# Input-projection tiles spread between the V units of a hybrid attention and state-space layer

## The diff under test

The 24 tiles of q, ga (attention gate) and gs (state-space gate) are now dealt out three ahead of each V unit, reading x directly and not a copy of its own rows. Their sums alternate between banks 6 and 7, V's turned tiles share banks 4 and 5 (the last one is in 6), and V's scratch `vx` lies elsewhere. The large buffers and the new ring now start at bs, behind the last V. Attention is filled with the 16 tiles of bs alone, one in each of 16 of its 18 steps; heads 14 and 15 have none. In the groups, C's second half of tiles comes at the end of group 1 instead of in the middle of group 2; the `cols` and `Cturn` steps of group 0 come later, `rows3` earlier (before the taps of the second x of group 0), and `rows4` and `rows5` after the first x unit of group 1. The v output leaves in three pieces.

```diff
-C1_GROUP = 2
+C1_GROUP = 1
...
+OWN_TILES = [(kind, c, i) for kind in ("q", "ga", "gs") for c in range(HALVES) for i in range(KT * WIDE // SLOT)]
+OWN_PER_V = len(OWN_TILES) // KT
+V_AND_OWN = [tile for m in range(KT) for tile in OWN_TILES[m * OWN_PER_V:(m + 1) * OWN_PER_V] + [("V", m, 0)]]
...
         add("x", (g, 0))
+        add("z", g, width=GW)
+        add("x", (g, 1))
         if g == C1_GROUP:
             add("C", 1, width=WIDE)
-        add("z", g, width=GW)
-        add("x", (g, 1))
...
-    for m in range(KT):
-        add("V", m)
-    for kind, rows in (("q", KT), ("ga", KT), ("gs", KT), ("bs", 2 * KT)):
-        for c in range(HALVES):
-            add(kind, c, rows, WIDE)
+    per = SLOT // WIDE
+    nks, at, base = (per,) * (KT // per), {}, len(tiles)
+    for t, (kind, n, i) in enumerate(V_AND_OWN):
+        width = P if kind == "V" else WIDE
+        at.setdefault((kind, n), []).append(base + t)
+        tiles.append((kind, n, i, KT if kind == "V" else per, width))
+    for (kind, n), of in sorted(at.items(), key=lambda u: (u[0][0] != "V", u[1][0])):
+        units.append(Unit(kind, n, of, (KT,) if kind == "V" else nks, P if kind == "V" else WIDE, EMPTIED_BY[kind]))
+    for c in range(HALVES):
+        add("bs", c, 2 * KT, WIDE)
...
-TAIL = UNITS[OWN_FIRST].first
+LATE_FIRST = AT["bs", 0]
+TAIL = UNITS[LATE_FIRST].first
...
         if g == 0:
-            before_evac("B", 0, [("rs", 1), ("evac", AT["dtf", 0]), ("cols",)])
-            steps.extend(conv_steps("B", 0))
-            unit("C", 0, [("Cturn", 0)] + conv_steps("C", 0) + [("rows1",)], {0: [("rows0",)]})
+            before_evac("B", 0, [("rs", 1), ("evac", AT["dtf", 0])])
+            unit("C", 0, [("rows1",)], {0: [("cols",)] + conv_steps("B", 0), 1: [("rows0",)]})
         else:
-            steps.extend(conv_steps("B", g, some(g - 2, ("S", g - 2))) + [("Cturn", g)] + some(g - 2, ("Sown", g - 2)) + conv_steps("C", g)
-                         + [("rows4",), ("rows5",)] * (g == 1))
-        unit("x", (g, 0), conv_steps("x", (g, 0), some(g - 1, ("T", g - 1, 0), ("T", g - 1, 1))) + some(g - 2, ("Y", g - 2)) + some(g - 3, ("YT", g - 3)))
+            steps.extend(conv_steps("B", g, some(g - 2, ("S", g - 2))) + [("Cturn", g)] + some(g - 2, ("Sown", g - 2)) + conv_steps("C", g))
+        unit("x", (g, 0), ([("Cturn", 0)] + conv_steps("C", 0) if g == 0 else []) + [("rows4",), ("rows5",)] * (g == 1)
+             + conv_steps("x", (g, 0), some(g - 1, ("T", g - 1, 0), ("T", g - 1, 1))) + some(g - 2, ("Y", g - 2)) + some(g - 3, ("YT", g - 3)))
+        unit("z", g, some(g - 1, ("T", g - 1, 2), ("T", g - 1, 3)) + some(g - 2, ("Yr", g - 2)) + [("rows2",)] * (g == 0))
+        made = conv_steps("x", (g, 1), [("rows3",)] * (g == 0))
+        unit("x", (g, 1), made[:2] + some(g - 1, ("T", g - 1, 4), ("L", g - 1)) + made[2:] + some(g - 1, ("Lm", g - 1)) + some(g - 2, ("Yn", g - 2)))
         if g == C1_GROUP:
             unit("C", 1)
-        unit("z", g, some(g - 1, ("T", g - 1, 2), ("T", g - 1, 3)) + some(g - 2, ("Yr", g - 2)) + [("rows2",)] * (g == 0))
-        made = conv_steps("x", (g, 1))
-        unit("x", (g, 1), made[:2] + some(g - 1, ("T", g - 1, 4), ("L", g - 1)) + made[2:] + some(g - 1, ("Lm", g - 1)) + some(g - 2, ("Yn", g - 2))
-             + [("rows3",)] * (g == 0))
...
-    for m in range(KT):
-        unit("V", m, [("vt", m - 1)] if m else [])
-    unit("q", 0, (), {0: [("vt", KT - 1)]})
-    unit("q", 1, (), {0: [("qt", 0)]})
-    unit("ga", 0, (), {0: [("qt", 1)]})
-
-    fill = [(kind, c, j) for kind, c in (("ga", 1), ("gs", 0), ("gs", 1), ("bs", 0), ("bs", 1)) for j in range(len(UNITS[AT[kind, c]].nks))]
+    for kind, n, j in V_AND_OWN:
+        i = AT[kind, n]
+        splits(UNITS[i].tiles[j] + 1 + AHEAD)
+        steps.append(("unit", i, j))
+        if j == len(UNITS[i].nks) - 1:
+            steps.append(("evac", i))
+        if kind == "V":
+            steps.extend([("vt", n - 1)] * (n > 0) + [("qt", n - 1)] * (n in (1, 2)))
+
+    fill = [("bs", c, j) for c in range(HALVES) for j in range(len(UNITS[AT["bs", c]].nks))]
+    fill_at = [i for i in range(HEADS + 2) if i not in (HEADS - 2, HEADS - 1)]
...
     for i in range(HEADS + 2):
-        filled = fill[i * len(fill) // (HEADS + 2):(i + 1) * len(fill) // (HEADS + 2)]
+        filled = [fill[fill_at.index(i)]] if i in fill_at else []
...
-            steps.extend([("score", i)] + [("turn", i - 1)] * (i > 0) + [("exp", i)])
+            steps.extend([("score", i)] + [("vt", KT - 1)] * (i == 0) + [("turn", i - 1)] * (i > 0) + [("exp", i)])
             give(i - 2)
             fill_in(filled, [("scale", i)])
+            if not filled:
+                steps.append(("scale", i))
...
+                elif i >= OWN_FIRST:
+
+                    c = UNITS[i].n
+                    if n == 0 and kind == "q":
+                        pe.wait_ge(y_used, GROUPS)
+                        pe.wait_ge(os_ready, GROUPS)
+                        pe.wait_ge(m_ready, GROUPS)
+                    elif n == 0 and kind == "ga":
+                        pe.wait_ge(qz_ready, c + 1)
+                    elif n == 0:
+                        wait_emptied(pe, AT["ga", c])
+                    own_unit(i, n)
```

More of the change, by code:

```diff
@@ L63 @@
 VROWS = [128, 128, 128, 128, STREAM - 512]
+VFIRST = PRE - META
+VOUT = [(0, 64, 3, VFIRST - 384), (64, 512 - VFIRST, 3, VFIRST - 320), (512 - VFIRST, META + OWN, 4, 0)]
 CWIN = OWN + HIST + 1
@@ L474, in build_program @@
             sqj = sb("sqj", [P, WIDE], F32, s)
-        with ExitStack() as s:
-            sb("past_z", [P, 6 * GW], F32, s)
-            vx = sb("vx", [P, 2, STREAM], F32, s)
         sb("past_ssd", [P, 19 * GW + 5 * P])
@@ L502, in build_program @@
             otok = sb("otok", [P, D], F32, s)
-            xoh = sb("xoh", [P, KT, OWN], F32R, s)
-            xol = sb("xol", [P, KT, OWN], F32R, s)
         with ExitStack() as s:
@@ L531, in build_program @@
                 cs = sb("cs", [48, KEYS], F32, e)
+            with ExitStack() as e:
+                sb("past_steps", [P, 6 * STREAM], F32, e)
+                vx = sb("vx", [P, 2, STREAM], F32, e)
             with ExitStack() as e:
@@ L570, in turned_pair @@
         def turned_pair(m):
-            return 4 + 2 * (m % 2)
+            return 6 if m == KT - 1 else 4
         def sum_bank(n):
@@ L609, in build_program @@
         yt_turned, os_hi, os_ready = sem("yt_turned"), sem("os_hi"), sem("os_ready")
-        mask_in, qz_clear, xo_ready = sem("mask_in"), sem("qz_clear"), sem("xo_ready")
+        mask_in, qz_clear = sem("mask_in"), sem("qz_clear")
         score_given, score_read, p_ready, pn_ready, p_turned, pt_ready, o_given, oa_hi, o_ready = (
@@ L685, in build_program @@
         KDONE = AT["K", KT - 1]
-        PAIRS = [pair(OWN_FIRST), pair(OWN_FIRST) + 1, pair(OWN_FIRST + 1), pair(OWN_FIRST + 1) + 1]
+        V_LAST = AT["V", KT - 2]
+        PAIRS = [pair(V_LAST), pair(V_LAST) + 1, pair(V_LAST + 1), pair(V_LAST + 1) + 1]
         def own_bank(i):
@@ L692, in own_bank @@
                 return 5 if i == AT["C", 0] else pair(i)
-            return PAIRS[(i - OWN_FIRST) % len(PAIRS)]
+            return PAIRS[(i - LATE_FIRST) % len(PAIRS)] if i >= LATE_FIRST else 6 + (i - OWN_FIRST) % 2
         block = ctx.enter_context(nc.Block())
@@ L706, in weights @@
                     wait_unit(sp, END_X)
-                    sp.wait_ge(xo_ready, 1)
                 to, n = raw_of(t)
@@ L814, in _ @@
                         pool.memset(qz[:, :, :], 0.0).then_inc(qz_clear, 1)
-                        pool.wait_ge(c_turned, GROUPS)
-                        pool.tensor_scalar(xoh[:, :, :], xh[:, :, PRE:STREAM].bitcast(F32), 1.0, None, ALU.mult)
-                        pool.tensor_scalar(xol[:, :, :], xl[:, :, PRE:STREAM].bitcast(F32), 1.0, None, ALU.mult).then_inc(xo_ready, 1)
                 elif kind == "evac" and (UNITS[step[1]].kind, UNITS[step[1]].n) == ("V", 0):
@@ L820, in _ @@
                     pool.dma_start(k_d, kT[:, :, STREAM - META - OWN:STREAM]).then_inc(out_k, 16)
-                elif kind == "evac" and (UNITS[step[1]].kind, UNITS[step[1]].n) == ("q", 1):
+                elif step == ("vt", KT - 1):
                     pool.wait_ge(v_added, KT)
-                    pool.dma_start(v_d[0:512 - (PRE - META), :], vt[PRE - META - 384:P, 3, :]).then_inc(out_v, 16)
-                    pool.dma_start(v_d[512 - (PRE - META):, :], vt[0:STREAM - 512, 4, :]).then_inc(out_v, 16)
+                    for r0, r1, t, p0 in VOUT:
+                        pool.dma_start(v_d[r0:r1, :], vt[p0:p0 + r1 - r0, t, :]).then_inc(out_v, 16)
                 elif kind == "evac" and (UNITS[step[1]].kind, UNITS[step[1]].n) == ("ba", 0):
@@ L828, in _ @@
                     pool.wait_ge(out_k, 16)
-                    pool.wait_ge(out_v, 32)
+                    pool.wait_ge(out_v, 16 * len(VOUT))
                     pool.dma_start(gfin[0:OWN, :], gfin_d[0:1, :].to_broadcast([OWN, D])).then_inc(gfin_in, 16)
```

(30 more changed lines are left out.)

## The program it belongs to

```python
h += 0.5 * swiglu(rmsnorm(h), ffn1_w_in, ffn1_w_out)
u = rmsnorm(h)
P = u @ w_in          # z | x, B, C | dt | q | k | v | f | gate_ssm | gate_attn
o_ssm = ssd(z, silu(conv(xBC)), dt)               # 32 heads, 8 groups, state 128
o_attn = forgetting_attention(q, k, v, log f)     # 16 heads of 64
merged = sigmoid(gate_ssm) * (o_ssm @ w_br_ssm) + sigmoid(gate_attn) * (o_attn @ w_br_attn)
h += merged @ w_out
h += 0.5 * swiglu(rmsnorm(h), ffn2_w_in, ffn2_w_out)
y = rmsnorm(h)
```

## Where the time went without the edit

| | before |
|---|---|
| median of 3 runs | 985.55 us (984.18 to 988.35) |
| the profiled execution's own time | 985.79 us |
| span of its slowest core | 984.0 us |
| TensorE matmul busy | 948.3 us (96%) |
| weight load busy | 850.9 us (86%) |
| VectorE busy | 613.1 us (62%) |
| ScalarE busy | 478.4 us (49%) |
| GpSimd busy | 85.0 us (9%) |
| read from memory | 141.96 MB |

### Its profile

One profiled execution on the slowest core, in us unless ns is written; L12 is line 12 of the kernel. 1 busy time (PEld: TensorE's weight loads), 2 busy tenths in 40 slices (PEclk: granted clock), 3 DMA queues, 4 the chain that ended last, 5 costly groups with the idle time before them and its releaser, 6 DMA issues.

```text
span 984.0 us, 17149 instructions; the slowest of 8 cores (977.7 to 984.0 us)
## 1 busy us (share of the span) xinstructions
PE 948.3 (96%) x6995; PEld 850.9 (86%) x6995; DVE 613.1 (62%) x857; ACT 478.4 (49%) x752; POOL 85.0 (9%) x97
## 2 busy tenths in 40 slices
PE   8999999999999999987999999999999899999997
PEld 6999999999999999976979999999998566655674
DVE  5554334443434435777868888885644677798995
ACT  5232223222221223574666667763212766778875
POOL 0110011100110011301100111111200000000000
PEclk9999999999999999998999999999999899999999
DMA  7332332243223212639353234332433996799994
GB/s 236 94 100 86 115 100 71 65 123 99 85 65 102 104 53 61 180 108 302 111 170 95 88 109 118 110 121 74 89 81 97 329 299 187 208 325 319 333 328 164
DMA packets 40982, 145.25 MB, mean 148 GB/s; under 512 B 5156, under 2 KB 5428, under 8 KB 40648
## 3 DMA queue, kind: packets, MB, share of 16 engines
q1 hardware_dynamic: 39332, 140.26, 46.3%
q0 software_dynamic: 1328, 3.64, 1.5%
q10 hardware_dynamic: 244, 0.26, 0.1%
HBM read 141.96 MB, written 2.17 MB: 146 GB/s over the span
## 4 chain that ended last, share of the span: by engine, by line
PE 73%; DVE 11%; ACT 5%; issue 5%; DMA 5%; SPq 0%; DVEq 0%; ACTq 0%
PE ps L1446 54%; PE ps L1474 12%; DVE cvt L1298 3%; DVE wl L1197 3%; PE ps L1425 2%; ACT wh L894 2%; DMA raw<-w 2%; DMA rawx<-w 2%; PE ps L1632 1%; DMA h<-x 1%; DVE xp L1147 1%; PE ps L1656 1%; PE ps L1587 1%; ACT cvt L977 1%; DVE xdd L1309 0%
## 5 line engine op out<-in xcount | busy, mean ns | idle before, releaser
L1446 PE MATMUL ps<-xh,wh 128*128 128x264 f32 (+1 forms) x1360 | 281.4, 288 | 4.2 <-DVE xl L1203 2.2
L1446 PE MATMUL ps<-xl,wh 128*128 128x264 f32 (+1 forms) x1360 | 277.7, 285 | 0.0
L1446 PE MATMUL ps<-xh,wl 128*128 128x264 f32 (+1 forms) x1360 | 277.5, 285 | 0.0
L1197 DVE TENSOR_TENSOR wl<-raw,wh 128x1024 fp32r<-128x1024 f32 (+2 forms) x183 | 223.4, 1230 | 80.2 <-ACT wh L894 78.5
L894 ACT ACTIVATE wh<-raw 128x1024 fp32r<-128x1024 f32 (+2 forms) x183 | 182.0, 1005 | 137.0 <-PE ps L1446 118.7
L1446 PEld LDWEIGHTS ps<-xh,wh 128*128 128x128 f32 (+1 forms) x1360 | 211.6, 188 | 7.1 <-issue 2.0
L1446 PEld LDWEIGHTS ps<-xl,wh 128*128 128x128 f32 (+1 forms) x1360 | 211.0, 188 | 0.0
L1446 PEld LDWEIGHTS ps<-xh,wl 128*128 128x128 f32 (+1 forms) x1360 | 210.5, 188 | 0.0
L1197 DVE TENSOR_TENSOR wl<-rawx,wh 128x1024 fp32r<-128x1024 f32 x80 | 96.2, 1222 | 17.8 <-ACT wh L894 16.5
L894 ACT ACTIVATE wh<-rawx 128x1024 fp32r<-128x1024 f32 x80 | 83.2, 1055 | 19.9 <-DMA rawx<-w 13.7
L1298 DVE SCALAR_TENSOR_TENSOR cvt<-xp,par_s,cvt 128x528 f32<-128x528 f32 (+1 forms) x96 | 69.3, 722 | 13.7 <-ACT cvt L977 11.4
(11 more groups left out here) (263 smaller groups left out, 1247.6 us busy)
## 6 DMA issues: line engine op xcount, KB each, us to landing
raw<-w SPq DMA_DIRECT2D x151, 512.0 KB, 4.4
rawx<-w SPq DMA_DIRECT2D x80, 512.0 KB, 9.4
raw<-w SPq DMA_DIRECT2D x24, 384.0 KB, 3.1
vt<-vadd SPq DMA_DIRECT2D x1, 2560.0 KB, 21.9
kT<-kadd SPq DMA_DIRECT2D x1, 2368.0 KB, 13.1
h<-x SPq DMA_DIRECT2D x4, 528.0 KB, 11.1
raw<-w SPq DMA_DIRECT2D x8, 256.0 KB, 2.6
sini_s<-sini POOLq DMA_DIRECT2D x8, 128.0 KB, 2.4
```

Of the source, the lines that this page charges most:

```text
L1197: dve.tensor_tensor(wl[:, t % SLOTS, 0:n], src, wh[:, t % SLOTS, 0:n].bitcast(F32), ALU.subtract).then_inc(rest_dve, 1)
L1446: ins = pe.matmul(bank(pair(i) + a, HALF, mrows), w[:, s, k * P:k * P + mrows], x[:, k, a * HALF:(a + 1) * HALF], start=k == 0 and w is wh ...
```

## On the chip

Change in run time: +1.1%.

| | before | after |
|---|---|---|
| median | 985.21 us (4 runs) | 995.9 us (4 runs, 995.65 to 996.4) |
| ratio, 95% interval | | 1.0106 (1.0085 to 1.0127) |
| the profiled execution's own time | 985.79 us | 996.4 us |
| span of its slowest core | 984.0 us | 994.6 us |
| TensorE matmul busy | 948.3 us | 948.6 us |

The change made the kernel 1.06% slower. Some executions, of the kernel before and of some of the altered ones, show a lower granted clock on some cores and are 13 to 98 us longer; the ranges, ratios and traces here leave them out.

A forecast was written before the change was run, and what follows sets the result against it. Limits taken: TensorE after K, then memory for the weight tiles, then TensorE in attention. 8 us of load losses less 2 us given back make 6, plus 5 early, 11 us: 974.5 us, range 966 to 982.

The forecast's parts named there:

- TensorE's work stays equal: Whole change: moving twenty-four tiles (1.39 us each on TensorE) between the V units leaves TensorE's work equal.
- The losses to loads between K and attention go: From 703.6 to 784.0 us: the old order needs some 72 of 80.4 us; the 8 us lost to loads go.
- A V unit with its three tiles asks for four loads in 10.6 us: V units: four loads per 10.6 us is far below what the full queue moved, so the 8 us loss goes.
- One microsecond before q: Ahead of q: about 1 us given back for the last turned ssm rows, half of the 2 us given back.
- A head with one tile lasts 3.65 us: Attention: a head with one tile lasts 3.65 us, still longer than the softmax chain.
- the 1 us that the forecast gave back for these two heads: Attention, heads 14 and 15: about 1 us given back, as they have no tile to cover the softmax.
- 5 us gained early by moving the decay rows: Early stage: TensorE waits 6.7 us for decay rows; their turn moves one 5.9 us unit later, 5 us counted.
- The tail stays: Last 84 us: the tail stays limited by weights, at 0.85 DMA share.
- The rival told there: Spread tiles and conv steps short of split weights, 0.6 us each, nothing gained early: about 993 us; slower had 0.03.

## Looking back

### Why the prediction was wrong

The forecast was 974.5 us, 11 us faster. The kernel became 10.7 us slower, 995.9 against 985.2 us.

**Main cause.** Three waits that had been hidden came onto TensorE's path, and none of them is extra work. First, the two large loads of the K and V additions (4.9 MB together) are tied to the first tile of group 2. As C's second half was moved ahead of that tile, they went out at 464.7 us and not at 442.0 us, so that they no longer ran under TensorE's long wait for the decay rows. The weight tile behind them landed 17.8 us after it was asked for, and TensorE waited 4.9 us for it. With these loads alone put back the kernel took 989.8 us, 6.1 us less. Second, the larger ring begins behind the last V unit with small buffer 0, which the last V's own tile still held. Four loads could go out only when that tile had been split, at 791.7 us, and the last V's evacuation stood behind the splits of three of them in VectorE's order, so that the first scores waited 3.7 us. With the rotation of the buffers continued alone the kernel took 992.4 us, 3.6 us less. Both together gave 985.8 us. Third, the first q tile stood right behind the K units and had to wait until the last turned rows of the state-space branch had been read out of their bank: 3.1 us on every core, and tiles at the lower clock behind it. With the three tiles behind each V and both other repairs the kernel took 980.3 us; this also took away the 1.1 us that were left ahead of the scores.

**TensorE's work stays equal: right.** 948.3 us busy before, 948.6 after. The 10.6 us between the two spans are waits, 28.8 us in all before and 39.4 after.

**The losses to loads between K and attention go: there to be had, and not had.** The forecast put them at 8 us. TensorE's own pieces from K end to the merge add up to about 144 us (8 x 6.43 of V and turns, 24 x 1.39 of q and gate tiles, 16 x 2.26 of heads, 16 x 1.39 of filling, 1 of small turns). The kernel before took 152.2 us on its slowest core, from which the forecast was read, and 150.6 on the mean, so 8 and some 6 us were there. The version with the three repairs took 145.1 us on the mean and got nearly all of it. The changed kernel took 153.7. On the slowest core before, the loss was in the main one wait of 3.5 us with a lowered clock from 764.8 us on: TensorE's turn of q waited for a copy (`qtok`) that stood in ScalarE's order behind a rounding, and the rounding for its load:

```profile
PE ps L1425 <- ACT qtok L872: 3.5, 1, 3.5
```

```profile
764.29 1.06 ACT L894 ACTIVATE wh<-rawx 128x1024 fp32r<-128x1024 f32 x1 [1.82 <-DMA rawx<-w]
765.25 0.67 ACT L872 ACTIVATE qtok<-ps,rcol 74x512 f32<-74x512 f32 x1
```

**A V unit with its three tiles asks for four loads in 10.6 us, far below what the full queue moved, so the loss goes: this step failed.** The average was right (a DMA share of 0.66, TensorE 20.00 of 20 us busy between 740 and 760). But a mean rate says nothing of the one place where the next buffer's last user is the tile directly before it. The old order had the same seam, with buffer 0 held by the last V's tile. But there V tiles came 5.9 us apart, and the four loads went out 21 us before the last V unit ended. With q and gate tiles 1.4 us apart around the last V they went out 8 us before.

**One microsecond before q: mis-sized.** It was 3.1 us on TensorE, and the granted clock fell behind it to the lower of its two levels (1.2 and 2.4 GHz): the next three tiles took 5.93 us, the three after them 4.13. So the term was about 5 us. The clock fell at 714.3 us, just behind the wait that ended at 713.8; in the two other holes it fell, at 489.0 and 803.0 us, while TensorE waited. The Trainium skill, "TensorE: Matmul & The Clock Gate", part 1, "What's actually happening", says that the clock's gate follows how busy the array was of late; by that rule a hole costs more than its length. The trace agrees: 1.8 us beyond the 3.1 here.

**A head with one tile lasts 3.65 us: right.** The steps of attention follow each other at 3.7 us (813.11 to 816.82 us, for one), and the softmax chain nowhere makes TensorE wait for more than 0.2 us, heads 14 and 15 included. So the 1 us that the forecast gave back for these two heads was not lost.

**5 us gained early by moving the decay rows: this step failed, twice.** The turn of the rows did start without a wait, one x unit later. But TensorE then waited 8.9 us for the copies of the turned rows, which stand in ScalarE's order behind the convolutions of B and C of group 1, where it had waited 6.7 us before; the first z tile of group 1 came at 464.6 us, 465.2 before. So the turn's wait was exchanged for a longer one behind it. With the loads put back z of group 2 started at 501.0 us, 500.1 before: the gain was nothing, and it is about what still parts the 980.3 us of the repaired version from the forecast. Second, what the move of C's second half does to the loads queued by tile number was not looked at, although the diff shows it: that is the 6.1 us.

**The tail stays: right.** From ba to the end 127.9 us before and 127.8 after.

**The rival told there, 993 us by weights short at every spread tile,** came near the time, by luck and not by its reason. Behind the first group, groups of three tiles took 4.13 to 4.18 us and V units 5.87 us, without waits between them.

Two rules of the Trainium skill bear on the two holes made by loads. "DMA: Bandwidth & Descriptors", section "Two DMAs through the same engine are not ordered", says that within a queue of one engine descriptors start in order. The trace agrees: the two large loads had landed at 486.0 us, and the tile behind them, asked for at 470.3, at 488.1; the median tile took 4.3 us. "TensorE: Matmul & The Clock Gate", section "Architectural detail", says that ScalarE's and VectorE's queues are strictly first in, first out. The trace agrees here too: the last V unit ended at 799.5 us, and its evacuation began only at 802.2, when the three splits listed ahead of it were done.

What stays open: z of group 2 starts at 501.4 us on core 0 and between 505.6 and 508.5 on the seven others. Core 0's wait for the late tile is shorter (1.3 us against 3.2 to 4.9), as the tile landed after 14.7 us there; why it did is not known. The decay-row move by itself was not tried. Nor was the first q tile with a wait for its own bank 6 alone, which might save the third wait without any reordering.

### What to carry to other kernels

When tiles of a weight stream are reordered, list everything that is keyed to a tile number or a buffer number: large side loads, the seam between two rings, the first use of a shared bank. Each had a moment at which it was harmless, and the mean load of memory does not show that moment. Before moving work behind an engine's last step, ask what that work needs first; a unit that needs nothing new (here a V unit of 5.9 us) is the one to put there.

### What the runs showed of the hardware

A wait can be dearer than its length, as the clock may fall with it. The traces have 18.2 us of lowered clock per core before (mean of eight), 24.7 us after and 15.5 us in the fastest version. Around the wait ahead of attention in the changed kernel the granted clock is 0.80 from 800 to 805 us and 0.51 from 805 to 810; the first scores, at 803.8, took 1.96 us where the later ones took 0.86. Not every wait has this: behind the one of 2.7 us within C's second half the fastest version kept a granted clock of 1.00.
